# RoPE's partner rows by TensorE rotation matmuls in place of DMA copies, and the layer norm's mean copied out of PSUM

**Profiler page.** How to read it: one execution, slowest core, us unless ns; L and a number is a source line. 1 busy time by engine, 2 the same in 40 slices (tenths; PEclk the granted TensorE clock), 3 DMA queues, 4 the chain that set the end, 5 groups by cost and what they waited for, 6 DMA issues and landing times.

```text
span 3817.8 us, 47328 instructions
## 1 busy us (share of the span) xinstructions
PE 3643.5 (95%) x17396; PEld 2871.8 (75%) x17396; DVE 1708.3 (45%) x2380; ACT 1494.3 (39%) x2436; POOL 1275.3 (33%) x584
## 2 busy tenths in 40 slices
PE   8999998999999999999999998999999999999997
PEld 7877786888788777778877676888744588777886
DVE  2634357443344433764325643503347554526042
ACT  3246633332323665243325544423224243444232
POOL 4422133444343112444443142444200011433442
PEclk9989999999999999999999999999999999999999
DMA  3411122232233111222232221222322200322222
GB/s 136 135 53 45 46 76 75 96 99 100 87 105 111 45 45 51 94 83 93 99 102 91 99 94 61 94 95 98 106 77 83 62 1 5 112 70 81 97 98 78
DMA packets 100865, 313.02 MB, mean 82 GB/s; under 512 B 26208, under 2 KB 26336, under 8 KB 99808
## 3 DMA queue, kind: packets, MB, share of 16 engines
q1 hardware_dynamic: 81792, 298.90, 23.5%
q10 hardware_dynamic: 18912, 11.88, 1.3%
HBM read 302.35 MB, written 5.24 MB: 81 GB/s over the span
## 4 chain that ended last, share of the span: by engine, by line
issue 51%; PE 28%; POOL 19%; DVE 1%; ACT 1%; POOLq 0%; DVEq 0%; DMA 0%; ACTq 0%; SPq 0%
POOL ring_r L2701 18%; PE ps L455 6%; PE ps L456 6%; PE ps L457 6%; PE ps L953 2%; PE ps L1053 1%; PE ps L791 1%; PE ps L972 1%; PE ps L1098 0%; PE ps L1129 0%; PE ps L1111 0%; PE ps L1089 0%; PE ps L1131 0%; PE ps L1121 0%; PE ps L1191 0%
## 5 line engine op out<-in xcount | busy, mean ns | idle before, releaser
L2701 POOL TENSOR_TENSOR ring_r<-ring,rounded_r 128x1024 fp32r<-128x1024 f32 x504 | 1237.8, 2459 | 2060.6 <-ACT rounded_r L1234 2060.3
L455 PE MATMUL ps<-source_hi,rounded_r 128*128 128x512 f32 x2560 | 1021.2, 399 | 85.1 <-DVE X_lo L1970 25.9
L1234 ACT ACTIVATE rounded_r<-ring 128x1024 fp32r<-128x1024 f32 x504 | 533.7, 1059 | 1299.3 <-PE ps L457 1199.5
L456 PE MATMUL ps<-source_hi,ring_r 128*128 128x512 f32 x2560 | 1008.4, 394 | 0.0
L455 PEld LDWEIGHTS ps<-source_hi,rounded_r 128*128 128x128 f32 x2560 | 488.4, 191 | 204.8 <-DVE N_lo L2279 29.5
L457 PE MATMUL ps<-X_lo,rounded_r 128*128 128x512 f32 x1536 | 603.9, 393 | 0.0
L456 PEld LDWEIGHTS ps<-source_hi,ring_r 128*128 128x128 f32 x2560 | 488.5, 191 | 101.3 <-issue 1.7
L457 PEld LDWEIGHTS ps<-X_lo,rounded_r 128*128 128x128 f32 x1536 | 292.1, 190 | 62.3
L457 PE MATMUL ps<-N_lo,rounded_r 128*128 128x512 f32 x768 | 302.9, 394 | 0.0
L2244 DVE SCALAR_TENSOR_TENSOR T<-ps,PAR,T 128x511 f32<-128x511 f32 (+1 forms) x176 | 131.5, 749 | 228.6 <-ACT T L1449 213.7
L455 PE MATMUL ps<-H_hi,rounded_r 128*128 128x512 f32 x512 | 199.2, 389 | 0.0
(11 more groups left out here) (500 smaller groups left out, 5574.3 us busy)
## 6 DMA issues: line engine op xcount, KB each, us to landing
ring<-in_weights SPq DMA_DIRECT2D x560, 512.0 KB, 3.3
X<-in_x SPq DMA_DIRECT2D x2, 1024.0 KB, 6.9
PAIR<-Z ACTq DMA_DIRECT2D x32, 64.0 KB
out_x<-X SPq DMA_DIRECT2D x4, 512.0 KB, 2.6
SWAP<-Z ACTq DMA_DIRECT2D x4, 256.0 KB, 6.1
MEM<-in_mem ACTq DMA_DIRECT2D x1, 1024.0 KB, 5.0
mem_keys<-Z ACTq DMA_DIRECT2D x1, 1024.0 KB, 3.9
diag_in<-Y ACTq DMA_DIRECT2D x8, 128.0 KB, 2.2
```

The lines of the kernel that those rows point to most:

```text
L455: mm(o, lh, rh, start=start, stop=False)
L456: mm(o, ll, rh, start=False, stop=False)
L1234: av(RH[:, j, :], ring[:, j, :], ACT.Copy).then_inc(w_hi, 1)
L2701: nc.gpsimd.tensor_tensor(RL[:, j, :], ring[:, j, :], RH[:, j, :].bitcast(F32), ALU.subtract).then_inc(w_lo, 1)
```

**Starting point.**

| what | before |
|---|---|
| time, median of 3 (lowest to highest) | 3818.09 us (3817.47 to 3819.66) |
| profiled execution: its own time, span | 3819.66 us, 3817.8 us |
| PE busy (matmuls) | 3643.5 us (95%) x17396 |
| DVE busy | 1708.3 us (45%) x2380 |
| ACT busy | 1494.3 us (39%) x2436 |
| POOL busy | 1275.3 us (33%) x584 |
| DMA read from HBM | 302.35 MB, 81 GB/s over the span |
| PAIR<-Z DMAs | 32 issues of 64.0 KB |

**Computes.**

```python
def partial_rope(t, cos, sin):
    half = ROPE_DIMS // 2                      # 8
    t1, t2, rest = t[..., :half], t[..., half:ROPE_DIMS], t[..., ROPE_DIMS:]
    return jnp.concatenate([t1 * c - t2 * s, t1 * s + t2 * c, rest], axis=-1)

def layer_norm(x, g, b):
    mu = jnp.mean(xf, axis=-1, keepdims=True)
    var = jnp.mean(jnp.square(xf - mu), axis=-1, keepdims=True)
    return (xf - mu) * lax.rsqrt(var + LN_EPS) * g + b

# token_mixing, per layer
z = x @ w_in
a_b, a_c, a_v, d_q, d_k, d_v, n_q, n_kv, n_g, m_g = jnp.split(z, SPLIT_POINTS, axis=-1)
dq, dk = partial_rope(d_q), partial_rope(d_k)          # 4 tiles of 128 rows each
nq = partial_rope(n_q)                                 # 4 tiles
kc, ks, kw = partial_rope(kv6[:, :, 0]), partial_rope(kv6[:, :, 2]), partial_rope(kv6[:, :, 4])   # 1 tile each
...
x = layer_norm(ALPHA * x + mix, ln1_g[l], ln1_b[l])
x = layer_norm(ALPHA * x + ffn, ln2_g[l], ln2_b[l])
```

**Modification.** The DMA copies of RoPE's partner rows, the `PAIR` buffers and their clearing go. In their place TensorE multiplies each of the 15 tiles of a layer by a constant 128x128 matrix `rot` (entries 1, -1 and 0, plain f32) into a PSUM bank, at points between the products, and VectorE multiplies that bank by `sin`, tile by tile; ScalarE's DMA issues of the swap of the two key-value tiles move behind the last copy of Z. In the layer norm ScalarE first copies the mean to SBUF (`MEAN`, in the place of `SHIFT`), VectorE subtracts that copy, and the subtractions of tiles 0 and 1 stand ahead of and behind the variance.

```diff
--- before.py
+++ after.py
@@ -54,8 +54,8 @@
 R_KC, R_NQ = ROPE_TILES.index(Z_KC), ROPE_TILES.index(Z_NQ)
 
 
-ROPE_GROUPS = [(Z_DQ, 0, ((0, 4),)), (Z_DK, 4, ((0, 4),)), (Z_KC, 8, ((0, 1), (2, 4))), (Z_NQ, 11, ((0, 4),))]
-ROPE_HALF = 8
+def rot_bank(r):
+    return 4 + r % 4 if r < R_NQ else 6 + r % 2
 
 
 VSG_N = 2 * P + 3 * NH
@@ -73,7 +73,7 @@
 
 CCOL = {}
 _at = 0
-for _name, _n in (("ident", P), ("lane", P), ("maskneg", P), ("mean", P), ("cmask", ST * NCMP),
+for _name, _n in (("ident", P), ("rot", P), ("maskneg", P), ("mean", P), ("cmask", ST * NCMP),
                   ("cvalid", ST * NCMP), ("cos", S), ("sin", S), ("eps", 1)):
     CCOL[_name] = (_at, _n)
     _at += _n
@@ -202,7 +202,6 @@
         PROB, PT = Z[:, 0:8, :], Z[:, 8:12, :]
         Y, YL = over("Y", 44, 12), over("Y_lo", 44, 12, F32R)
         SCR = Y[:, 4:12, :]
-        PAIR = [over(f"PAIR{b}", 56 + 4 * b, RING) for b in range(2)]
         YB = over("YB", 56, ST).rearrange("p t (h d) -> p t h d", h=DH)
         YC = over("YC", 60, ST).rearrange("p t (h d) -> p t h d", h=NH)
         DV = over("DV", 64, ST)
@@ -270,7 +269,7 @@
         zc = sem("zc")
         tokc = sem("tokc")
         gsig = sem("gsig")
-        rot = [sem(f"rot{b}") for b in range(2)]
+        rot = sem("rot")
         rope = sem("rope")
         cmpin = sem("cmpin")
         cmp_step = sem("cmp_step")
@@ -306,9 +305,9 @@
         ln = {k: sem(f"ln_{k}") for k in ("dve", "xc", "qadd", "sums", "act", "y", "hi")}
         LN_DVE, LN_FIRST, LN_SUM, LN_VAR = 3, 1, 2, 3
         LN_SHIFT, LN_MEAN, LN_SQMEAN = 1, 2, 3
-        LN_ACT, LN_MSQ, LN_STD = KT + 2, KT + 1, KT + 2
+        LN_ACT, LN_MCOPY, LN_MSQ, LN_STD = KT + 3, KT + 1, KT + 2, KT + 3
         SQ = [T1[:, 4, :], T1[:, 5, :]]
-        QSUM, SHIFT = T1[:, 6, :], T1[:, 7, :]
+        QSUM, SHIFT, MEAN = T1[:, 6, :], T1[:, 7, :], T1[:, 7, :]
         JUNK = sb("JUNK", [P, 1])
 
         PAR2 = sb("PAR2", [P, NPAR2])
@@ -353,7 +352,7 @@
                 g2=g2.rearrange("p k s -> p (k s)").rearrange("p (q a t) -> p q a t", q=QU, a=2),
                 xt=xt.rearrange("p (q t) -> p q t", q=QU), bktok=bktok.rearrange("p (a n c) -> p a n c", a=2, n=2),
                 vtok=CSF[:, L * 256:L * 256 + 256].rearrange("p (n c) -> p n c", n=2),
-                sh=(CSF[:, 512:768] if L == 0 else CST[:, CCOL["lane"][0]:CCOL["lane"][0] + 2 * P]).rearrange("p (n h i) -> p n h i", n=2, h=2)))
+                sh=(CSF[:, 512:768] if L == 0 else CST[:, CCOL["rot"][0]:CCOL["rot"][0] + 2 * P]).rearrange("p (n h i) -> p n h i", n=2, h=2)))
         ROWS = VSGF[0:NHR, 0:S]
         CAST = LE[:].rearrange("p a b c t -> p (a b c t)")[0:NHR, 0:D]
         TMP = [RS[:], over("TMP", 72, 1)[:, 0, :]]
@@ -618,15 +617,29 @@
                         product(W0 + i * RING + j, j, j, XH, XL)
 
 
+                def rotate(r0, r1):
+                    for r in range(r0, r1):
+                        if r > R_NQ:
+                            pe.wait_ge(rope, l * NR + r - 1)
+                        elif r >= 4:
+                            pe.wait_ge(rope, l * NR + r - 3)
+                        mm(ps[:, rot_bank(r), :], cst("rot"), Z[:, ROPE_TILES[r], :], start=True, stop=True).then_inc(rot, 1)
+
                 pe.wait_ge(cst_in, 16)
                 pe.wait_ge(const_r, 1)
                 for q in range(Z_DQ // RING, C_Z // RING):
                     for j in range(RING):
                         pe.wait_ge(zc, l * C_Z + q * RING + (j + 1))
                         product(W0 + q * RING + j, j, j, XH, XL)
+                        if q == C_Z // RING - 1 and j == 0:
+                            pe.wait_ge(zc, l * C_Z + q * RING + RING)
+                            rotate(R_KC, R_NQ)
+                    if Z_DQ // RING < q < C_Z // RING - 1:
+                        rotate((q - 1) * RING - Z_DQ, q * RING - Z_DQ)
                 pe.wait_ge(zc, l * C_Z + C_Z + 4)
                 for j in range(RING):
                     tokens(W0 + (B_VSG + j), j, j, VSG_N)
+                rotate(R_NQ, R_NQ + 2)
 
                 pe.wait_ge(rope, l * NR + R_NQ)
                 pe.wait_ge(cmpin, l + 1)
@@ -637,6 +650,7 @@
                         ins = mm(ps[0:NB, 4 + kv, 0:P], BLK[:, kv, c % 2, e, :], w(j, e),
                                  start=(c % 2 == 0 and e == 0), stop=(c % 2 == 1 and e == 7))
                     ins.then_inc(used, 1)
+                rotate(R_NQ + 2, NR)
                 pe.wait_ge(tokc, l * 8 + 4)
                 for j in range(2):
                     tokens(W0 + n_split(B_DV + j), j, j, DH * P)
@@ -1262,6 +1276,7 @@
             def layer_norm(l, i, bias, following):
                 s, at = ln, l * 2 + i
                 act.wait_ge(s["sums"], at * 3 + LN_MEAN)
+                av(MEAN, ps[:, 4, :], ACT.Copy).then_inc(s["act"], 1)
                 av(SQ[KT % 2], ps[:, 4, :], ACT.Square).then_inc(s["act"], 1)
                 act.wait_ge(s["dve"], at * 3 + LN_VAR)
                 av(RS[:], QSUM, ACT.Sqrt, bias=cst("eps")).then_inc(s["act"], 1)
@@ -1306,43 +1321,25 @@
                     if j:
                         ahead(Q, j)
                     av(Z[:, j, :], ps[:, j, :], ACT.Copy).then_inc(zc, 1)
-                def pairs(g):
-                    first, r0, parts = ROPE_GROUPS[g]
-                    act.wait_ge(zc, l * C_Z + 4 + Z_DQ + (g + 1) * RING)
-                    if g < 2:
-                        act.wait_ge(lam_step, l * 2 + 1)
-                    else:
-                        act.wait_ge(rope, l * NR + 4 * (g - 1))
-                    for h in (0, HD):
-                        for a in (0, ROPE_HALF):
-                            src, dst = h + a, h + ROPE_HALF - a
-                            act.dma_start(PAIR[g % 2][dst:dst + ROPE_HALF, :, :], Z[src:src + ROPE_HALF, first:first + RING, :]).then_inc(rot[g % 2], 16)
-
-                def exchange():
-                    act.wait_ge(rope, l * NR + R_KC + 1)
-                    for r in range(2):
-                        act.dma_start(SWAP[(1 - r) * HD:(1 - r) * HD + HD, :, :], Z[r * HD:r * HD + HD, Z_KC:Z_VC + 1, :]).then_inc(kv_swap, 16)
-
-                with act.Fori(1, Z_DQ // RING) as i:
+                with act.Fori(1, Z_NQ // RING) as i:
                     for j in range(RING):
                         act.wait_ge(used, C + i * RING + (j + 1))
                         ahead(Q + i, j)
                         av(Z[:, bass.ds(i * RING + j, 1), :], ps[:, j:j + 1, :], ACT.Copy).then_inc(zc, 1)
-                for g in range(len(ROPE_GROUPS)):
-                    q, first = Z_DQ // RING + g, ROPE_GROUPS[g][0]
+                for q, first in ((Z_NQ // RING, Z_KC), (Z_NQ // RING + 1, Z_NQ)):
                     for j in range(RING):
                         act.wait_ge(used, C + q * RING + (j + 1))
                         ahead(Q + q, j)
                         av(Z[:, first + j, :], ps[:, j, :], ACT.Copy).then_inc(zc, 1)
-                        if first == Z_NQ and j == 1:
-                            exchange()
-                    pairs(g)
                 def passed(c):
 
                     act.wait_ge(used, C + c + 1)
                     if not B_PHI <= c + 3 < B_DV:
                         round_chunk(Q + (c + 3) // RING, (c + 3) % RING)
 
+                act.wait_ge(rope, l * NR + R_KC + 1)
+                for r in range(2):
+                    act.dma_start(SWAP[(1 - r) * HD:(1 - r) * HD + HD, :, :], Z[r * HD:r * HD + HD, Z_KC:Z_VC + 1, :]).then_inc(kv_swap, 16)
                 for c in range(B_VSG, B_PHI):
                     passed(c)
                 for t in range(ST):
@@ -1944,12 +1941,14 @@
 
                 def less(*tiles):
                     for n in tiles:
-                        tt(X[:, n, :], X[:, n, :], ps[:, 4, :], ALU.subtract)
-
+                        tt(X[:, n, :], X[:, n, :], MEAN, ALU.subtract)
+
+                dve.wait_ge(s["act"], at * LN_ACT + LN_MCOPY)
+                less(0)
                 dve.wait_ge(s["act"], at * LN_ACT + LN_MSQ)
                 dve.wait_ge(s["sums"], at * 3 + LN_SQMEAN)
                 tt(QSUM, ps[:, 5, :], SQ[KT % 2], ALU.subtract).then_inc(s["dve"], 1)
-                less(0)
+                less(1)
                 dve.wait_ge(s["act"], at * LN_ACT + LN_STD)
                 v.reciprocal(RS[:], RS[:])
                 if at == 2 * DEPTH - 1:
@@ -1958,7 +1957,7 @@
                     dve.drain()
                     if t < KT:
                         stt(X[:, t, :], X[:, t, :], par(gain, t, 1), RS[:], ALU.mult, ALU.mult).then_inc(s["y"], 1)
-                    if t + 1 < KT:
+                    if 2 <= t + 1 < KT:
                         less(t + 1)
                     if t >= 1 and at == 2 * DEPTH - 1:
                         n = t - 1
@@ -2081,8 +2080,6 @@
                 C = l * CPL
                 dve.wait_ge(par_in, l * 16 + 16)
 
-                for b in range(2):
-                    v.memset(PAIR[b][:], 0.0)
```

(29 more changed lines are left out.)

**Forecast.** TensorE was taken as the bound where the change acts; rotations 25.5 us, less 3.4 us of filled waits, plus 1 us for VectorE's turns, less 0.4 us in layer norms, gave about 22.5 us more: 3840.5 us, range 3834 to 3846.

**Effect.** New time over old: 1.0089, so slower.

The changed kernel takes 3851.64 us (median of 4, 3850.53 to 3854.9) and the kernel before 3818.66 us in the same comparison: 33.0 us more, ratio 1.0089 (95% interval 1.0073 to 1.0104). The forecast was 3840.5 us with a range of 3834 to 3846: the direction held, the size did not.

The account below looks back on a forecast made before the run.

Parts of the forecast that it names:

- TensorE is the bound in the projection stage, and a rotation costs about 0.85 us: Layer 1's projection, 75 to 215 us: TensorE waits little; 30 f32 rotations at 0.85 us each add 25.5 us.
- The idea that TensorE has room: Strongest not-slower case: rotations pass like ordinary products, 7 us, waits vanish, layer norms gain: 3812 us; chance of faster 0.02.
- The late rotations fill 3.4 us of waits: Ahead of each layer's value projection, two late rotations fill 1.7 us of the 3.5 us wait: -3.4 us in all.
- The layer norm comes out at about zero: Four layer norms: mean's copy delays the variance 0.58 us, tile 1's subtraction leaving the loop returns 0.68 us; sum -0.4 us.
- ScalarE's freed issue slots lie off the path, and 1 us covers the new waits: Freed DMAs, clears and ScalarE issue slots cost nothing; key-tile rotations waiting for VectorE's turns get 1 us in all.

**Why the prediction was right about the direction and too small.**

The main cause of the 33.0 us is the 30 rotation matmuls on an engine that had no room for them: with matmuls of their size alone added to the kernel before, the time rose by 20.1 us (ratio 1.0059, 1.0042 to 1.0076). The new layer norm alone added 5.6 us (1.0018, 1.0008 to 1.0028), and the trace shows 2.8 and 2.9 us of waiting for a swap that the change issues later. 20.1 + 5.6 + 5.7 = 31.4 of 33.0 us; the first two are differences of totals, each uncertain by several us. The forecast of 22.5 us had the rotations nearly right and the other two at next to nothing.

**TensorE is the bound in the projection stage, and a rotation costs about 0.85 us: right.** Four rotations between products took 3.43 us, 0.857 us each, almost four times the 0.23 us step of an ordinary product; their operands are plain f32 and those of a product fp32r, which was not varied by itself. With 22 of them issued twice the loss grew by 16.7 us, 0.76 us each. The idea that TensorE has room fell.

**The late rotations fill 3.4 us of waits: right in kind, too small.** The forecast let the pair of rotations behind the compression fill 1.7 us of the wait in front of the value projection in each layer. In the kernel before that wait is 3.5 us in layer 1 and 2.9 us in layer 2; with matmuls of the rotations' size added it is gone in both. From the compression's first matmul to the last of the value projection, 5.1 and 2.7 us come back, 7.8 us in all: 35.6 and 33.4 us before became 32.2 and 32.4 us, and 32.4 and 32.3 us in the changed kernel, with 1.7 us of added matmuls in each. That the pair ahead of the compression fills the other part is a reading of the order of the matmuls; the pairs were not tried apart. In layer 1 there is 1.6 us more to gain than the wait: behind it the granted clock is at its lower level, 1.2 GHz, and seven steps take about 0.43 us instead of 0.23 us. In layer 2 the steps behind the wait stay at 0.23 us, so the clock gives nothing back there. That 22.1 us were forecast for the rotations less the waits that they fill, and 20.1 us measured, is in part luck: the waits gave back more than forecast, while the second block, where no matmul was added, took 3.3 us more in that run's profile.

**The layer norm comes out at about zero: wrong; this step failed.** It set the mean's copy (0.58 us) against a subtraction saved in the loop (0.68 us), and took the subtraction that moved ahead of the variance as free. That one lasted 2.45 us: with the copy, both its operands lie in SBUF, and GpSimd's remainder of a weight chunk, 2.34 us, runs at the same time; it ended 0.55 us after GpSimd's. The variance, the square root, the reciprocal and all that follows stand behind it, and TensorE's wait behind each norm grew by 1.6 to 1.8 us, four times. With the mean read from PSUM the same subtraction took 0.69 us beside the same GpSimd work, and the wait fell from 10.49 to 9.20 us. The Trainium skill, "SBUF — State Buffer", section "SBUF: two separate sides", says that a VectorE operation with two SBUF inputs and a GpSimd operation that reads SBUF exclude each other for a whole instruction, whichever starts first holding the port pair. By that rule the trace agrees: 0.69 us with one input in PSUM, 2.45 us with both in SBUF. The trace before had the sign of it too: the same subtraction from PSUM took 0.68 us beside a GpSimd operation, while a multiplication of 128x512 with both operands in SBUF took 2.68 us beside a GpSimd operation and ended 0.55 us after it, and the next one, with GpSimd idle, took 0.68 us:

```profile
151.91 2.39 POOL L2701 TENSOR_TENSOR ring_r<-ring,rounded_r 128x1024 fp32r<-128x1024 f32 x1 [3.05 <-ACT rounded_r L1234]
152.17 2.68 DVE L2114 TENSOR_TENSOR PAIR<-PAIR,CST 128x512 f32<-128x512 f32 x1 [10.88 <-DMA PAIR<-Z]
154.77 0.68 DVE L2115 TENSOR_TENSOR Z<-Z,CST 128x512 f32<-128x512 f32 x1
```

**ScalarE's freed issue slots lie off the path, and 1 us covers the new waits: wrong; the second step that failed.** That 1 us was allowed for rotations that wait for VectorE's turns, and the trace of the changed kernel lists no wait of a rotation. The forecast looked at the DMA copies that go, and not at the issue of the swap of the key-value tiles, which the change moves from the second to the last copy of the quad; the wait that this makes stood in the sum at nothing. The swap then starts 10.9 us later, VectorE stands idle for 16.5 us, and needs 12 us more to build what the compression reads: TensorE waits 2.8 and 2.9 us. With the swap issued behind the second copy again, the operand was ready 3.3 us early, and both waits went. The loss measured then was 24.6 us (ratio 1.0061, 1.0045 to 1.0078), an interval that still overlaps that of the whole change. With the swap early and the two subtractions from PSUM together, 22.0 us remained (1.0054, 1.0037 to 1.0071), just clear of the 33.0 us (1.0073 to 1.0104). The forecast's 22.5 us comes near what the change costs without the two steps that were missed; as the waits filled and the second block were off as well, and in opposite directions, it is not a sum that was right in its other terms.

**What stays open.** Of the 33.6 us by which the two profiles differ, 26.2 us lie in the two layers and 7.4 us in the second block, whose instructions the change leaves alone: 1804.0 us before and 1811.4 us after. In six further profiles of kernels that share its code it took 1802.1, 1805.1, 1807.3, 1809.3, 1810.0 and 1810.4 us. The granted clock goes with this in part: summed over slices of about 10 us, TensorE was at its lower level for some 71 us of the second block in the two shortest of the other kernels (1802.1 and 1805.1 us), 77 us before and 84 us after. As a product's step there is 0.43 us instead of 0.23 us, 7 us more at that level are worth at most some 3 us, an estimate, so less than half of the 7.4 us. Why the clock falls more often in one execution than in another, and whether the change has a share in it, was not tried. The same holds in the layers: from the compression to the first norm of layer 1 it was some 31 us before, 22 us after, and 24 us with the new layer norm alone, which adds no matmul.

**What to carry to other kernels.**

TensorE waited for none of the copies that DMA made here; moved onto an engine that is busy nearly all the time, the work costs its length less the waits that it happens to fill, and a neighbouring operation of the same kind in the trace tells that length. A diff's minor moves need the same costing as its main one: for every transfer that is issued later, find its next reader and the slack in front of it, and for every operand that moves from PSUM to SBUF, look at what GpSimd does at that moment.

**What the runs showed of the hardware beyond what was expected.**

A 128x512 subtraction on VectorE took 2.45 us with two SBUF operands beside a GpSimd operation of 2.34 us, and 0.69 us with one operand in PSUM in the same place. A single wait of 3.5 us on TensorE was followed by a stretch at the lower clock, with steps of 0.43 us instead of 0.23 us, so filling it gave back 5.1 us, more than its length; a wait of 2.9 us at the same place in layer 2 was followed by steps of 0.23 us. Kernels with the same code in their last 1800 us differed there by up to 9 us (1802.1 to 1811.4 us), and ten executions of one kernel, the one with the new layer norm alone, by 10.7 us, from 3818.4 us at a mean granted clock of 0.982 to 3829.1 us at 0.978. That is the size of the smaller effects here: those were told apart by the waits in the trace, not by the totals.
